# Router logits with the weights stationary on four column groups

### What does this kernel compute?

```python
x = x + gate1 * (merged @ p['w_out'])
h = rmsnorm(x, p['norm2_g']) * (1 + scale2) + shift2
...
g_logits = (t @ p['moe_w_group']).astype(jnp.float32) + p['moe_b_group']
e_logits = ((t @ p['moe_w_expert']).astype(jnp.float32) + p['moe_b_expert']).reshape(-1, N_GROUPS, EXPERTS_PER_GROUP)
```

### What was edited?

The 20 router columns are padded with zeros to 32 and made the stationary operand; the 128 turned tokens move. The product over feature block k goes to column group k mod 4, so four partial sums of 32 rows come to stand on the 128 partitions. ScalarE copies them to SBUF, and a second product with a selection matrix of 128 x 20 sums the four groups and puts the tokens back on the partitions. This second product runs one TensorE iteration after the logits, and VectorE's bias add moves from tile t-3 to tile t-4. Padding and selection matrix are made at the start of the phase in tiles that are no longer in use.

```diff
--- before.py
+++ after.py
@@ -2331,10 +2331,18 @@
         rep = sb("o_rep", [P, 3, 2, D])
         wo_hi, wo_lo = sb("o_wo_hi", [P, 2, KD, 512]), sb("o_wo_lo", [P, 2, KD, 512])
         m_hi, m_lo = sb("o_m_hi", [P, 2, KD, P]), sb("o_m_lo", [P, 2, KD, P])
-        wr = sb("o_wr", [P, KD, 20])
+        LANES = 4
+        WR_MAIN = 6
+        wr_main = sb("o_wr", [P, WR_MAIN, 32])
+        wr_rest = c.mod[:, :, :].rearrange("p a s -> p (a s)")[:, 0:64].rearrange("p (k n) -> p k n", n=32)
+        pick = c.gain[:, :, :, :].rearrange("p a k s -> p (a k s)")[:, 0:20]
+
+        def wr(k):
+            return wr_main[:, k] if k < WR_MAIN else wr_rest[:, k - WR_MAIN]
         br, stat = c.vec[:, 0:20], c.vec[:, 20:60].rearrange("p (a t) -> p a t", a=4)
         spare = c.xa[:, :, :].rearrange("p a t -> p (a t)")
         xh = spare[:, 0:3 * D].rearrange("p (r n) -> p r n", r=3)
+        lanes = spare[:, 3 * D:3 * D + 2 * P].rearrange("p (r n) -> p r n", r=2)
         ht = spare[:, 4 * D:5 * D].rearrange("p (k n) -> p k n", k=KD)
         po = ctx.enter_context(nc.psum_tensor("o_po", [P, 2, 512], F32))
         pt = ctx.enter_context(nc.psum_tensor("o_pt", [P, 2, 4, P], F32))
@@ -2346,6 +2354,7 @@
             "projected", "scaled", "x2_set", "squared", "var_set", "std_set", "own_dve", "h2_set"))
         x_in, h2_stored = [sem(f"x_in{i}") for i in range(3)], [sem(f"h2_stored{i}") for i in range(3)]
         turned, ht_set, logit_ready, logit_set = (sem(n) for n in ("turned", "ht_set", "logit_ready", "logit_set"))
+        lane_ready, lane_set, pad_set, pick_set = (sem(n) for n in ("lane_ready", "lane_set", "pad_set", "pick_set"))
         slices = [(half, k) for half in range(2) for k in range(KD)]
         block = ctx.enter_context(nc.Block())
 
@@ -2363,7 +2372,9 @@
             for s in range(2):
                 for r in range(3):
                     sp.dma_start(rep[:, r, s], c.mod_rows[2 * r + s].partition_broadcast(P)).then_inc(rep_in, 16)
-            sp.dma_start(wr[:, :, :], io["w_router"]).then_inc(r_in, 16)
+            sp.wait_ge(pad_set, 2)
+            sp.dma_start(wr_main[:, :, 0:20], io["w_router"][:, 0:WR_MAIN]).then_inc(r_in, 16)
+            sp.dma_start(wr_rest[:, :, 0:20], io["w_router"][:, WR_MAIN:KD]).then_inc(r_in, 16)
             sp.dma_start(br, io["b_router"].partition_broadcast(P)).then_inc(r_in, 16)
             sp.wait_ge(wo_split, KD)
             for t in range(3):
@@ -2403,21 +2414,31 @@
                     mm.then_inc(turned, 1)
 
             def logits(t):
+
                 pe.wait_ge(ht_set, 2 * t + 2)
                 if t == 0:
-                    pe.wait_ge(r_in, 32)
+                    pe.wait_ge(r_in, 48)
                 if t >= 2:
                     pe.wait_ge(logit_set, t - 1)
                 for k in range(KD):
-                    mm = pe.matmul(pl[:, t % 2, 0:20], ht[:, k], wr[:, k], start=(k == 0), stop=(k == KD - 1))
-                mm.then_inc(logit_ready, 1)
-            for t in range(TILES + 2):
+                    at = 32 * (k % LANES)
+                    mm = pe.matmul(pl[at:at + 32, t % 2, 0:P], wr(k), ht[:, k], start=(k < LANES), stop=(k >= KD - LANES))
+                mm.then_inc(lane_ready, 1)
+
+            def join(t):
+                if t == 0:
+                    pe.wait_ge(pick_set, 1)
+                pe.wait_ge(lane_set, t + 1)
+                pe.matmul(pl[:, t % 2, P:P + 20], lanes[:, t % 2], pick, start=True, stop=True).then_inc(logit_ready, 1)
+            for t in range(TILES + 3):
                 if t < TILES:
                     project(t)
                 if 1 <= t < TILES + 1:
                     turn(t - 1)
-                if t >= 2:
+                if 2 <= t < TILES + 2:
                     logits(t - 2)
+                if t >= 3:
+                    join(t - 3)
 
         @block.vector
         def _(dve):
@@ -2434,8 +2455,11 @@
 
             def logit(t):
                 dve.wait_ge(logit_ready, t + 1)
-                dve.wait_ge(r_in, 32)
-                dve.tensor_tensor(c.logits[:, t], br, pl[:, t % 2, 0:20], ALU.add).then_inc(logit_set, 1)
+                dve.wait_ge(r_in, 48)
+                dve.tensor_tensor(c.logits[:, t], br, pl[:, t % 2, P:P + 20], ALU.add).then_inc(logit_set, 1)
+            dve.memset(wr_main[:, :, 20:32], 0.0).then_inc(pad_set, 1)
+            dve.memset(wr_rest[:, :, 20:32], 0.0).then_inc(pad_set, 1)
+            dve.tensor_reduce(pick, c.ident[:, :].rearrange("p (l s) -> p s l", l=LANES)[:, 0:20], AX.X, ALU.add).then_inc(pick_set, 1)
             m_rest(0)
             for n in range(len(slices)):
                 wo_rest(n)
@@ -2465,9 +2489,9 @@
                 own.did(dve.scalar_tensor_tensor(xh[:, t % 3], x2, stat[:, 3, t:t + 1], rep[:, 2, s], ALU.mult, ALU.mult))
                 own.settle()
                 dve.tensor_tensor(xh[:, t % 3], xh[:, t % 3], rep[:, 1, s], ALU.add).then_inc(h2_set, 1)
-                if t >= 3:
-                    logit(t - 3)
-            for t in range(TILES - 3, TILES):
+                if t >= 4:
+                    logit(t - 4)
+            for t in range(TILES - 4, TILES):
                 logit(t)
 
         @block.scalar
@@ -2486,8 +2510,13 @@
                 for half in range(2):
                     act.wait_ge(turned, 2 * t + half + 1)
                     if t >= 1 and half == 0:
-                        act.wait_ge(logit_ready, t)
+                        act.wait_ge(lane_ready, t)
                     act.activation(ht[:, 4 * half:4 * half + 4], pt[:, half], ACT.Copy).then_inc(ht_set, 1)
+            def lane_copy(t):
+                act.wait_ge(lane_ready, t + 1)
+                if t >= 2:
+                    act.wait_ge(logit_ready, t - 1)
+                act.activation(lanes[:, t % 2], pl[:, t % 2, 0:P], ACT.Copy).then_inc(lane_set, 1)
             m_high(0)
             for n in range(len(slices)):
                 wo_high(n)
@@ -2504,7 +2533,11 @@
                 act.activation(stat[:, 2, t:t + 1], stat[:, 1, t:t + 1], ACT.Sqrt).then_inc(std_set, 1)
                 if t >= 1:
                     turn(t - 1)
+                if t >= 2:
+                    lane_copy(t - 2)
             turn(TILES - 1)
+            lane_copy(TILES - 2)
+            lane_copy(TILES - 1)
 
 
 def phase_e_route(c):
```

### What does the profiler show before the change?

The page is one execution under the profiler, slowest core; times in us unless marked ns, Lnnn a source line. Parts: engine busy times, 40 slices in busy tenths (PEclk is TensorE's granted clock), DMA queues, the critical chain, the costliest instruction groups (busy, mean ns, idle before and its releaser), DMA issues. The chain is left out here.

```text
span 2325.4 us, 57153 instructions
## 1 busy us (share of the span) xinstructions
PE 2039.4 (88%) x24513; PEld 1770.6 (76%) x24513; DVE 989.2 (43%) x2230; ACT 686.3 (30%) x1621; POOL 440.9 (19%) x556
## 2 busy tenths in 40 slices
PE   8899999988747993898989989869898499999986
PEld 8788888868734772898988979768787388888862
DVE  1467455334875334454545545453544300000006
ACT  2301111236646543343433423220222111111113
POOL 0000000004630004444444521112100000000003
PEclk9999999999878986899999989979998599999998
DMA  6133333303313434121112200036321499999967
GB/s 255 55 109 102 118 121 125 117 32 138 101 39 134 156 111 147 51 47 46 40 26 62 47 14 4 19 107 198 115 91 55 184 356 356 354 359 355 356 234 271
DMA packets 114184, 326.04 MB, mean 140 GB/s; under 512 B 18768, under 2 KB 65456, under 8 KB 102704
## 3 DMA queue, kind: packets, MB, share of 16 engines
q1 hardware_dynamic: 81488, 245.83, 29.9%
q0 software_dynamic: 10800, 41.95, 5.1%
q10 hardware_dynamic: 21680, 35.13, 4.4%
HBM read 256.43 MB, written 66.44 MB: 139 GB/s over the span
## 5 line engine op out<-in xcount | busy, mean ns | idle before, releaser
L2746 PEld LDWEIGHTS f_pab<-f_xt,f_w 128*128 128x128 f32 x2240 | 257.1, 193 | 17.4 <-issue 17.4
L2746 PE MATMUL f_pab<-f_xt,f_w 128*128 128x128 f32 x2240 | 257.4, 276 | 0.8 <-ACT f_xt L2776 0.8
L308 PE MATMUL b_ps<-b_h_hi,b_w_lo 128*128 128x512 f32 (+1 forms) x672 | 239.4, 356 | 9.1 <-DVE b_h_lo L382 9.1
L308 PE MATMUL b_ps<-b_h_lo,b_w_hi 128*128 128x512 f32 (+1 forms) x672 | 238.6, 355 | 0.0
L308 PE MATMUL b_ps<-b_h_hi,b_w_hi 128*128 128x512 f32 (+1 forms) x672 | 238.2, 354 | 0.0
L308 PEld LDWEIGHTS b_ps<-b_h_hi,b_w_lo 128*128 128x128 f32 x672 | 127.7, 190 | 27.0 <-issue 8.5
L2002 DVE TENSOR_TENSOR q_zz<-d_two_i,q_pn 128x128 f32<-128x128 f32 x400 | 100.2, 284 | 102.7 <-PE q_pn L1855 101.8
L308 PEld LDWEIGHTS b_ps<-b_h_hi,b_w_hi 128*128 128x128 f32 x672 | 127.6, 190 | 17.7
L308 PEld LDWEIGHTS b_ps<-b_h_lo,b_w_hi 128*128 128x128 f32 x672 | 127.8, 190 | 17.2
L2761 PE MATMUL f_po<-f_w,f_act 128*128 128x512 f32 x280 | 129.0, 603 | 3.8 <-issue 1.0
L2800 DVE TENSOR_TENSOR f_act<-f_act,f_pab 128x256 f32<-128x256 f32 x35 | 14.8, 421 | 257.0 <-ACT f_act L2781 257.0
(11 more groups left out here) (476 smaller groups left out, 4691.1 us busy)
## 6 DMA issues: line engine op xcount, KB each, us to landing
f_w<-in_w SPq DMA_DIRECT2D x35, 2048.0 KB, 10.5
f_w<-in_w SPq DMA_DIRECT2D x35, 1024.0 KB, 10.3
ys_scratch<-f_out ACTq DMA_DIRECT2D x35, 512.0 KB, 9.2
b_wmod<-in_w_mod ACTq DMA_DIRECT2D x16, 1024.0 KB, 6.8
w_first<-in_w_in SPq DMA_DIRECT2D x14, 1024.0 KB, 4.8
sig_scratch<-b_stage POOLq DMA_DIRECT2D x20, 640.0 KB, 3.2
c_bc<-row_scratch SPq DMA_DIRECT2D x20, 512.0 KB, 3.8
su_scratch<-d_stage SPq DMA_DIRECT2D x16, 640.0 KB, 2.9
```

The lines of the kernel that those rows point to most:

```text
L308: mm = pe.matmul(ps[j % 2][:, n, 0:width], rounded(wt[:, j // 2, k, (j % 2) * P:(j % 2 + 1) * P]), rounded(ht[:, k, first:first + width]), ...
L2746: mm = pe.matmul(pab[:, b, w, f * P:(f + 1) * P], w13[:, b, w, k, f * P:(f + 1) * P], xt[:, b, k], start=(k == 0), stop=(k == KD - 1))
```

### How fast was the old version?

| what | value |
|---|---|
| time, median of 3 runs | 2333.58 us (2332.47 to 2334.44) |
| span of the profiled execution | 2325.4 us, 57153 instructions |
| TensorE busy, whole span | 2039.4 us (88%) |
| VectorE busy | 989.2 us (43%) |
| ScalarE busy | 686.3 us (30%) |
| mean granted TensorE clock | 0.930 |

### What was predicted before the run?

It took TensorE to set the pace in the stage that projects, normalises and routes the rows. Four tiles' 37 us plus a fifth's 7 less 1.4 gave about 42 us more: 2375 us, between 2362 and 2385.

### What happened to the run time?

Slower: a run takes 1.6% more time than it did.

The changed kernel took 2369.71 us (median of 4 runs, 2367.78 to 2371.73) against 2334.01 us before: a ratio of 1.0157, with a 95% interval of 1.0143 to 1.0172. It is slower by about 36 us.

What follows compares the result with a forecast made beforehand.

Steps and rivals of the forecast that it cites:

- The wait: From tile 2 on, TensorE sits out the normalisation chain, from the eviction to the end of the bias add: 8.45 us.
- The clock: TensorE's idle lets the granted clock fall, so the products after it start at half speed: some 2.0 us lost per stall.
- The period: One stalled tile takes 8.45 + 1.2 + 11.2 + 2.0 = 22.9 us, 9.3 us more, on four tiles: 37 us.
- The fifth: A fifth stalled tile, without the split of a later tile, pays about 7 us.
- The logits: Column-group products and join replace 1.86 us per tile: 0.7 to 2.1 us, estimated 1.2, worth 0.7 us per tile.
- The tiles ahead of the first wait: The first two tiles, before TensorE has to wait, gain about 1.4 us.
- The tail: The last iteration waited for the normalisation chain before too, so the tail comes out about even.

### Why was the prediction right?

**The main cause.** The change moved VectorE's bias add of the logits from tile t-3 to tile t-4 in iteration t, to the end of an iteration whose work begins only after TensorE has projected that iteration's tile. But the logit products of tile t-2, which TensorE reaches right after the same projection, still wait for the bias add of tile t-4, since they reuse its half of the PSUM buffer. So TensorE stood until VectorE and ScalarE had gone through the whole normalisation, six times for 42.3 us in all, at most 7.75 us at once, and the projection behind the wait began at half clock. With only the bias add put back, and all the rest of the change kept, the kernel took 2327.18 us in place of 2369.71, against 2332.63 for the kernel before, run beside it on the same chip. With only the bias add moved, and nothing else changed, the kernel before rose from 2332.63 to 2388.5 us with the same 42.3 us of waits.

**The prediction's steps.** It forecast 2375 us; 2369.71 was measured. Its sum was 42 us more than before, all of it in the stage, the part of the phase in which the ten tiles are projected, normalised and routed; the stage became 41.2 us longer (134.27 to 175.43, from the second eviction of tile 0, VectorE's read of that projected half out of PSUM, to the last bias add).

- *The wait.* It read the chain from the last eviction of a projection to the end of the bias add as 8.45 us in the kernel before and said that TensorE would sit it out. The chain was 8.44 us in the changed kernel, and the logits began 8.58 us after the eviction. Right.
- *The clock.* It took 2.0 us per stall for a projection that begins at half clock, from a slow stretch earlier in the trace. After the five waits that stand ahead of a projection, that projection took 0.9 to 2.4 us longer than before, 1.8 on average, from its first product to its last eviction (12.06 to 13.57 us against 11.19). Right, and slightly large. With TensorE kept at work through the wait by idle products the granted clock stayed at 1.00, the period was 20.60 us, and the stage became 13.9 us shorter (175.43 to 161.53). Over the five stalled periods this is 12.2 us, 2.4 us each: the 1.8 of the projection and 0.65 of logits and join, which took 1.46 us at half clock in place of 0.81. The granted clock was 0.50 to 0.51 in the stretch after each of the five waits. The Trainium skill, page "TensorE: Matmul & The Clock Gate", section "Loop structure matters more than you think", warns of this pattern, a wait in every round of the loop after which the products run at the lower clock; its example waits for a DMA. The trace agrees, with a wait for VectorE in its place.
- *The period.* For one tile, 13.57 us before, it forecast 8.45 for the wait, 1.2 for logits and join, 11.2 for the projection and 2.0 for the clock, 22.9 us, in four tiles; 22.11, 22.94, 23.37 and 23.62 were measured. Their mean is 23.0: 8.58, 1.46 and 12.97 for the projection with its slow part. The closeness is in part luck, since the parts ahead of the projection were put 0.4 us too low and the clock 0.2 too high. The fifth, forecast 7 us longer than before, was 7.5 us longer (21.05 against 13.57).
- *The logits.* It put the new products and the join at 1.2 us, an estimate between 0.7 and 2.1 for which it named no row. They took 0.81 us at full clock and 1.46 at half clock after a wait, so without a wait it sized the gain of the column groups too small: 0.7 us per tile forecast, about 0.8 measured in the periods (12.79 against 13.57). The tiles ahead of the first wait gained 1.8 us, where 1.4 was forecast. The 16 product records had begun and the join could start after 0.57 us (1705.55 to 1706.12), 36 ns a record. The old ones took 107 ns (1.71 us for 16), with other shapes; the idle products, which also move 128 columns but use the whole array, took 114 ns a record (60 in 6.86 us). So the groups overlap by a factor of about 3. The Trainium skill, page "TensorE: Matmul & The Clock Gate", section "Measured speedup vs the span model", gives 2.38 for three column tiles and 3.07 for four row tiles, on longer products; the ratio here, for four column tiles, is of that size.
- *The tail.* It was forecast to come out even, because the last iteration waited for the normalisation before too. It became 2.3 us shorter (16.57 to 14.31). The last turn of a tile began 2.1 us later after the eviction (8.44 us against 6.34), but from there to the end it took 5.87 us in place of 10.23: the last two sets of old logits ran at half clock, 3.44 and 3.60 us, while the new products took 1.01 us at half clock and, in the last set, 0.57 at full. This is the term that was most off, and it lies on the side of the measured time.

**The sum, from the runs.** Per stage of ten tiles: before, 134.3 us. Column groups, join and copy without the late bias add: 9.4 us less. The wait alone, with the clock kept: 36.6 us more (161.53 - 124.89). That is about the five waits ahead of a projection, four of 7.75 us and one of 5.67. The sixth, 5.67 us, stands in the tail, which is no longer for it (12.56 us with the clock kept, 12.89 with the bias add put back): TensorE waited there for the normalisation before too, and the idle products spared the last logits the half clock. The clock that falls in it: 13.9 us more. Together 175.4 us, 41.2 us above before.

**What isn't settled.** The medians of the whole times differ by some 36 us, the stage in the two profiled executions by 41.2. Those two executions differ by 43.7 us in span: beside the stage, 2.3 us lie ahead of it and 0.3 behind. The medians rest on other executions too, whose stages are not recorded, and after a wait the slow stretch itself varies in length; so where the 5 us between the two figures lie stays open. Likewise the kernel with the bias add put back gained 5 to 6 us in its time (interval 2 to 9) where its stage shows 9.4, and keeping the clock up made the time 9.3 us shorter (2369.71 to 2360.45) where the stage shows 13.9.

### What carries over to other kernels?

When a step is added to a software pipeline and a consumer is moved by one iteration for it, the release that the consumer gives moves too, and the wait for the buffer to come free may stay where it was. For each such wait, write down in which iteration, and behind which other work of that engine, the release is now issued. Here the consumer's input was ready early enough for its old place: with the bias add left there the stage was 9.4 us shorter than before. A stall of TensorE in a loop also has to be priced at the clock after it; in this kernel that was 13.9 us on top of 36.6.

### What was not expected of the hardware?

The slow stretch after equal stalls is not equally long. After 7.75 us of idle the changed kernel's TensorE began its logits at 1726.16, 1748.26, 1771.20 and 1794.58 us, and the projection's products fell from a pitch of 0.43 us to 0.23 at about 1729.4, 1753.4, 1777.2 and 1801.1: 3.2, 5.1, 6.0 and 6.5 us later. The growing periods (22.11, 22.94, 23.37 and 23.62 us) follow from that: each further microsecond at half clock makes the period about half a microsecond longer. Why the stretch grew, no run shows.

The change is also worth more in a stalled loop than in a full one. With the late bias add in both, the column groups shorten the stage by 20.0 us (195.38 to 175.43), with the early one by 9.4 us (134.27 to 124.89). Most of this is the logits: right after the idle time the old ones took 3.41 us and the new ones with the join 1.46, a gain of 1.95 us, where at full clock it was 0.90 (1.71 against 0.81).
